# A decoder layer on eight cores: activation tables asked for ahead of need, VectorE's order in the feed-forward blocks, and the last store on another queue

**Profile.** One profiled execution on the slowest core, in us unless ns is written; L12 is line 12 of the kernel. 1 busy time (PEld: TensorE's weight loads), 2 busy tenths in 40 slices (PEclk: granted clock), 3 DMA queues, 4 the chain that ended last, 5 costly groups with the idle time before them and its releaser, 6 DMA issues.

```text
span 277.9 us, 5457 instructions; the slowest of 8 cores (274.2 to 277.9 us)
## 1 busy us (share of the span) xinstructions
PE 267.8 (96%) x1925; PEld 249.8 (90%) x1925; DVE 141.5 (51%) x263; ACT 91.6 (33%) x172; POOL 36.7 (13%) x38
## 2 busy tenths in 40 slices
PE   7799999999999999999999997999999999999993
PEld 7599999999999889999999995999999999999992
DVE  0365537642240466063742458756656566575622
ACT  3476328032341110001315462424224242342223
POOL 2353037240000043104112100000000000000000
PEclk9999999999999999999999997999999999999999
DMA  6999557100497009999999999999999999991002
GB/s 140 285 344 338 202 154 233 71 1 0 123 303 254 2 2 222 234 316 317 319 349 192 46 179 359 336 342 333 335 310 332 319 346 333 344 319 51 1 2 76
DMA packets 19395, 60.89 MB, mean 219 GB/s; under 512 B 3620, under 2 KB 4136, under 8 KB 19368
## 3 DMA queue, kind: packets, MB, share of 16 engines
q1 hardware_dynamic: 18928, 59.48, 71.3%
q10 hardware_dynamic: 440, 1.06, 2.2%
HBM read 59.41 MB, written 1.12 MB: 218 GB/s over the span
## 4 chain that ended last, share of the span: by engine, by line
PE 89%; DMA 3%; DVE 3%; ACT 2%; issue 1%; SPq 0%; DVEq 0%; ACTq 0%
PE ps L1178 34%; PE ps L1259 31%; PE ps L1436 11%; PE ps L1398 5%; DMA ring<-w_kv 3%; PE ps L1329 2%; PE ps L1445 1%; DVE kv_lo L788 0%; ACT L755 0%; ACT L748 0%; DVE wd_lo L1104 0%; ACT kv_hi L610 0%; ACT xn2n L769 0%; DVE rstd L1122 0%; PE ps L1187 0%
## 5 line engine op out<-in xcount | busy, mean ns | idle before, releaser
L1259 PE MATMUL ps<-kv_hi,xh_mov 128*128 128x512 f32 x336 | 62.5, 321 | 1.5 <-ACT kv_hi L610 1.1
L1259 PEld LDWEIGHTS ps<-kv_hi,xh_mov 128*128 128x128 f32 x336 | 51.8, 188 | 6.9 <-issue 2.1
L1178 PEld LDWEIGHTS ps<-xn2n,more 128*128 128x128 f32 x368 | 43.9, 194 | 1.1
L1178 PE MATMUL ps<-xn2n,more 128*128 128x129 f32 x368 | 43.9, 277 | 0.0
L1259 PE MATMUL ps<-kv_lo,xh_mov 128*128 128x512 f32 x168 | 35.5, 320 | 0.2 <-DVE kv_lo L788 0.2
L1259 PEld LDWEIGHTS ps<-kv_lo,xh_mov 128*128 128x128 f32 x168 | 27.7, 188 | 2.8 <-issue 0.4
L1178 PEld LDWEIGHTS ps<-xn2n,ring 128*128 128x128 f32 x240 | 28.0, 191 | 0.6
L1178 PE MATMUL ps<-xn2n,ring 128*128 128x129 f32 x240 | 28.1, 274 | 0.0
L762 ACT ACTIVATE hid_hi<-hid 128x128 fp32r<-128x128 f32 x22 | 6.8, 311 | 38.8 <-DVE hid L1142 37.2
L536 POOL TENSOR_TENSOR xh_mov<-xh_raw,xh_mov 128x1024 fp32r<-128x1024 f32 (+1 forms) x7 | 15.9, 2277 | 22.8 <-ACT xh_mov L617 22.8
L788 DVE SCALAR_TENSOR_TENSOR kv_lo<-ring,vecs_sb,kv_hi 128x1032 fp32r<-128x1032 f32 (+2 forms) x9 | 10.7, 1210 | 14.4 <-ACT kv_hi L610 14.4
(11 more groups left out here) (257 smaller groups left out, 371.2 us busy)
## 6 DMA issues: line engine op xcount, KB each, us to landing
more<-w_gu SPq DMA_DIRECT2D x24, 512.0 KB, 17.4
ring<-w_gu SPq DMA_DIRECT2D x20, 512.0 KB, 17.2
more<-w_down SPq DMA_DIRECT2D x12, 512.0 KB, 17.9
ring<-w_down SPq DMA_DIRECT2D x10, 512.0 KB, 17.7
ring<-w_quo SPq DMA_DIRECT2D x8, 512.0 KB, 10.2
ring<-w_kv SPq DMA_DIRECT2D x7, 516.0 KB, 10.4
more<-w_out SPq DMA_DIRECT2D x7, 512.0 KB, 10.6
xh_raw<-x_hist SPq DMA_DIRECT2D x5, 512.0 KB, 6.6
```

What stands on the lines that cost most here:

```text
L1178: ins = pe.matmul(out, w[:, i, :], mov(k), start=begin and i == 0, stop=end and i == len(ks) - 1)
L1259: ins = pe.matmul(out, tokens(j, x, k), c(w[:, k]), start=first and head, stop=last and w is kv_lo)
```

**Starting point.**

- median of 3 runs: 279.94 us (279.94 to 280.43)
- the profiled execution, its own time: 279.44 us
- span of its slowest core (core 6): 277.9 us
- spans of all cores: 274.2 to 277.9 us
- TensorE busy in that span: 267.8 us (96%)
- VectorE, ScalarE, GpSimd busy: 141.5, 91.6, 36.7 us

**Reference program.**

```python
def rmsnorm(x, g):
    r = x * rsqrt(mean(x * x, axis=-1) + EPS)
    return r * g
...
h2 = rmsnorm(x, g_ffn)
a = einsum('btd,df->btf', h2, w_gate)      # D = 1024, D_FF = 2816
bu = einsum('btd,df->btf', h2, w_up)
x = x + einsum('btf,fd->btd', silu(a) * bu, w_down)
...
y_prompt = rmsnorm(x_prompt, g_final)
y_sample = rmsnorm(x_sample, g_final)
```

**Patch.** ScalarE: two activations of one number are added whose result nobody reads; each asks for a table ahead of the instruction that needs it, one for Sqrt between the first two `wd_hi`, one for Sigmoid behind the root. `wd_hi` of the blocks from 2 on is made one block later than before. VectorE: `wd_lo` likewise, ahead of the sample product and not behind it; the sample products of the first blocks are put off by up to two blocks, and block 8 is the first with its own at its place again. SP stores the first half before the second, and ScalarE stores the sample.

```diff
@@ tables of steps and rules
-    "act_roots": "ffn_std roots_loaded ...
+    "act_roots": "norm_loaded ffn_std sig_loaded roots_loaded ...
+        SAMPLE_IN = {0: (), 1: (), 2: (0,), 3: (1,), 4: (2,), 5: (3, 4), 6: (5,), 7: (6, 7)}
@@ SyncE
+            sp.wait_ge(*at("y_first"))
+            store(y_d[:, 0:W], y_tok[:, 0:W])
             sp.wait_ge(*at("y_second"))
             store(y_d[:, W:], y_tok[:, W:])
-            sp.wait_ge(*at("y_first"))
-            store(y_d[:, 0:W], y_tok[:, 0:W])
-            sp.wait_ge(*at("s_y_out"))
-            store(y_s_d, s_out[:, 2, :])
+            sp.wait_ge(sample_stored, 16)
             sp.wait_ge(stored, n_out[0])
@@ ScalarE
             wd_high_part(0)
+            act.activation(root[:, 0:1], eps[:], ACT.Sqrt).then_inc(ev["norm_loaded"], 1)
             wd_high_part(1)
             act.wait_ge(*at("ffn_ssq"))
             act.activation(rstd2[:], ps[:, 6, 0:N], ACT.Sqrt, bias=eps[:], scale=1.0 / D).then_inc(ev["ffn_std"], 1)
+            act.activation(root[:, 1:2], eps[:], ACT.Sigmoid).then_inc(ev["sig_loaded"], 1)
...
                 act.activation(hid_hi[:, f % 3, :], hid[:, f % 3, CHUNK], ACT.Copy).then_inc(hid_high, 1)
-                if f + 2 < FT:
-                    wd_high_part(f + 2)
+                if 1 <= f < FT - 1:
+                    wd_high_part(f + 1)
...
             act.activation(s_part[:, 1:2], ps[:, S_SSQ_BANK, 0:1], ACT.Sqrt, bias=eps[:], scale=1.0 / D).then_inc(ev["s_y_std"], 1)
+            act.wait_ge(*at("s_y_out"))
+            act.dma_start(y_s_d, s_out[:, 2, :]).then_inc(sample_stored, 16)
@@ VectorE
                    .then_inc(hid_split, 1)
-                sample_part(f)
-                if f + 2 < FT:
-                    wd_low_part(f + 2)
+                if 1 <= f < FT - 1:
+                    wd_low_part(f + 1)
+                for i in SAMPLE_IN.get(f, (f,)):
+                    sample_part(i)
```

More of the change, by code:

```diff
@@ L91 @@
     "act_heads": "k_by_tok w_exp h_squared",
-    "act_roots": "ffn_std roots_loaded y_squared*2 y_std s_y_sum y_first s_y_std",
+    "act_roots": "norm_loaded ffn_std sig_loaded roots_loaded y_squared*2 y_std s_y_sum y_first s_y_std",
     "dve_norm": "wg_scaled own_ssq wg_lo*2 own_rstd own_xn own_hn hist_rstd hist_coef std_out",
@@ L264, in trunk_program @@
     x_total = place("x_total", [P, N])
-    root = place("root", [P, 1])
+    root = place("root", [P, 3])
     xn2n = place("xn2n", [P, KT, N])
@@ L309, in trunk_program @@
         half_in = sem("half_in")
-        stored = sem("stored")
+        stored, sample_stored = sem("stored"), sem("sample_stored")
         rows_out, rows_in = sem("rows_written"), sem("rows_in")
@@ L762, in _ @@
                 act.activation(hid_hi[:, f % 3, :], hid[:, f % 3, CHUNK], ACT.Copy).then_inc(hid_high, 1)
-                if f + 2 < FT:
-                    wd_high_part(f + 2)
-            act.activation(root[:], eps[:], ACT.Sqrt).then_inc(ev["roots_loaded"], 1)
+                if 1 <= f < FT - 1:
+                    wd_high_part(f + 1)
+            act.activation(root[:, 2:3], eps[:], ACT.Sqrt).then_inc(ev["roots_loaded"], 1)
             for i in range(2):
```

**Outcome.** Faster: a run takes 1.2% less time than it did.

| | before | after |
|---|---|---|
| median of 4 runs each, on the same chip | 279.94 us (279.48 to 280.43) | 276.53 us (276.29 to 277.48) |
| ratio after / before | | 0.9882, 95% interval 0.9847 to 0.9917 |
| the profiled execution, its own time | 279.44 us | 276.50 us |
| span of the slowest core | 277.9 us (core 6) | 274.9 us (core 1) |

The change is faster by 1.2%. Runs in which the cores of one die worked at a lower granted clock and took some per cent longer are left out of all medians, and since every run of the pair `after_again` and `e10_early_filler` was of that kind (297 to 301 us), that pair is compared by cores 4 to 7 alone.

What follows compares the result with a forecast made beforehand. TensorE, 89% of the chain, was taken to bound the kernel. Core 5: 277.2 - 2.22 - 0.35 = 274.6 us, the span falling 3.3; the profiled 279.44 becomes 276.15, the forecast 276.3 us, range 275.3 to 277.7 us.

Steps and rivals of the forecast that it cites:

- The two losses: TensorE waits 2.08 us before down(1) on all cores; a fallen clock behind it costs 1.60 us on cores 1, 2, 6.
- Down(0) did not wait for it before and does not now.: At block 0's down step: TensorE never waited for block 0's `hid_lo`, which moves 1.28 plus 0.1 us earlier.
- The tables: ScalarE around block 0: the early Sqrt load gains 0.1 us, the early Sigmoid load 1.28 us.
- VectorE's backlog: Two sample products in blocks 5 and 7 make block 8's hidden values latest; cost nothing, up to 2.6 us without cover.
- SP's queue: Up(7) is issued 6.2 us later, near 173.2, and needed near 191; its landing was queueing, so cost nothing.
- The end: At the program's end, ScalarE issues the sample's store at 275.05 instead of SP at 275.40: 0.35 us less.
- the half stores land last: At the program's end: the case in which issuing the sample's store from ScalarE gains 0.
- the prediction's own sign: A sign of being wrong: a last landing later than 2.3 us after the sample is ready.
- The slowest core: Core 5 becomes the slowest at 274.6 us, core 6 reaching 273.7, so the span falls by 3.3 us, not 4.2.
- the second rival: A core starts late, before the FFN, or the runs' 0.5 us stay: 276.8 to 277.9 us; chance 0.13.

Runs made afterwards that it cites:

- the first two runs: The kernel before with the two early table loads alone, 277.99 us, and the kernel before with the new order of splits and sample products alone, 277.84 us.
- after_again: The unaltered change measured once more, in more rounds, beside the kernel with five filler products; slowest of cores 4 to 7 ended at 275.85 us.
- e10_early_filler: The change plus five unread products ahead of the second weight step of the first two history tiles; slowest of cores 4 to 7 at 277.1 us.

**Why the prediction was right, and where its terms were off.**

The forecast was 276.3 us; 276.53 us was measured, and the mechanism is the one that was argued. That the total came so close is in part luck, as the terms show.

- **The two losses.** Both are gone on every core. That the second follows from the first is shown by the filler products: with the wait filled, the clock stays up on all eight cores. That only together the loads and the order clear the wait is shown by the first two runs, which leave 1.0 and 0.26 us of it.
- **"Down(0) did not wait for it before and does not now."** This is the step that failed, by 0.29 us. No idle time stood at down(0) in the trace of before, but it started 11.38 us behind the first gate product, and 11.09 us wherever the Sigmoid load is early; with the order alone it stays at 11.38, without the Sigmoid load it is at 11.26. It waited for block 0's hidden values: in these three kernels it starts 0.36 to 0.39 us behind the end of their `hid_lo` on every core, however late that is, and in the change 1.41 us behind it. The row of up products ahead of it covers this wait. Before, on core 6:

```profile
164.57 1.95 PE L1178 MATMUL ps<-xn,more 128*128 128x129 f32 x16
```

Its modelled end, 166.52, leaves no idle time ahead of down(0) at 166.57. In the change the same row starts as far behind the first gate product (9.38 us), and its modelled end, 168.01, lies beyond the start of down(0) at 167.77. The one error runs through three numbers. TensorE's stretch gains 2.60 us where 2.22 was predicted (0.29 here, 2.23 at down(1), under 0.1 from later blocks). The loads alone leave 1.0 us of wait and not 0.6; there a second slip adds to it, since down(1) starts 0.25 us behind the end of `hid_lo` and the 0.6 was counted to that end. And `hid_lo` of block 1 has 0.87 us to spare and not 1.2: it came when predicted, 11.68 us behind the first gate product against a predicted 11.66, but TensorE was there 0.29 us earlier.
- **The tables.** The load of Sqrt was costed at 0.1 us because the second `wd_lo` would be late. It brought 0.12 us at down(0) when it stood alone, and nothing where the Sigmoid load is early too. The reciprocal starts at 162.59 on core 1; with that core's first gate product 1.49 us later than in the execution before, this is the predicted 161.1.
- **VectorE's backlog.** It was costed at nothing. From block 2 on, the latest hidden values are those of block 8, as predicted: its `hid_lo` ends at 202.58 on core 1 and its down step starts at 203.87, so 1.29 us are left.
- **SP's queue.** It was costed at nothing too. Up(7) is issued at 174.94, at 173.45 on the old core's time (predicted 173.2), lands at 182.64 and is used at 192.2. Here is the row of its landing:

```profile
L460 SPq DMA_DIRECT2D ring<-w_gu x1: 328/328/328, 174.9 to 174.9; - x1
...
DMA to landing us min/median/max: 7.7/7.7/7.7
```

- **The end.** 0.35 us was taken; it is about 0.1 us (from the sample's result to the end 2.7 us before and 2.6 us after, medians over the cores). ScalarE does issue the store 0.08 us behind the result, but the halves hold its landing up. I had bounded this from below by "the half stores land last" and chosen the other value, since the 2.2 and 2.07 us agreed; the run without the halves shows that in the change 0.75 us of the store's 2.2 us is due to those halves. By the prediction's own sign (a last landing later than 2.3 us after the result) this term failed on cores 2, 3 and 5 of the change, with 2.42 to 2.58 us; the slowest core had 2.26.
- **The slowest core.** Core 5 was named with 274.6 us, by its lead over core 6; it was core 1 with 274.9 us. Which core is late changes with each execution, and what remains is the second rival in part: a late start, by a wait for the first weights and a low clock there. The errors of the stretch (+0.38) and of the end (-0.25) nearly cancel, and the late core makes up the rest.

**What to carry to other kernels.**

Look at the waits of the engine that bounds the kernel, and behind each of them at the granted clock: here a wait of 2.1 us cost 3.7 us on three cores of eight. A wait of 1.0 us at the same place cost no more than itself, but one of 1.03 us at the end of another kernel did lower the clock, so the length of a wait does not tell by itself. Two edits that each leave a rest of a wait can clear it together, so price them together, and check for a wait that pipelined instructions hide ahead of the one that shows. A landing time read while a queue is full is the queue's, and says little about what a later issue would take; a second queue for a small store bought 0.1 us here, where larger stores were still on their way. And look where filler products come to stand before reading a result from them.

**What the runs showed of the hardware that was not expected.**

- After a wait of 2.06 to 2.08 us the granted clock fell on three of eight cores and stayed up on five; after 1.0 us, and after 0.26 us, at the same place it fell on none of eight. After waits of 1.03 to 2.11 us at the end of the kernel with slots held longer it fell on six of eight.
- The same chunk landed in 13.9 to 16.7 us with 9 or 10 chunks ahead of it, in 5.9 to 9.6 us with 3 to 6, and in 3.2 to 5.5 us with none.
- A store of the sample took 1.4 us to land alone and 2.2 us behind two larger ones from another engine.
- Holding slots two sample products longer made no block wait for its weights and cost 1.0 to 2.1 us of wait at the FFN's end, with a lower clock behind it on six cores; four products longer cost 17 to 25 us of the stretch.
